# All eight gather blocks directly behind gate and up, both scatter halves together

**Profile.** How to read it: one execution, slowest core, us unless ns; L and a number is a source line. 1 busy time by engine, 2 the same in 40 slices (tenths; PEclk the granted TensorE clock), 3 DMA queues, 4 the chain that set the end, 5 groups by cost and what they waited for, 6 DMA issues and landing times.

```text
span 1347.2 us, 17648 instructions
## 1 busy us (share of the span) xinstructions
PE 1314.3 (98%) x6157; PEld 637.3 (47%) x6158; DVE 614.4 (46%) x1354; ACT 290.3 (22%) x556; POOL 0.2 (0%) x4
## 2 busy tenths in 40 slices
PE   8999989999999999999999999899999999999996
PEld 7645543444434443444386455434434443444432
DVE  3456654334434444344464666433434344344435
ACT  3333211111111111111242342211111111111112
POOL 0000000000000000000000000000000000000000
PEclk9999999999999999999999999999999999999998
DMA  6733829999999999999747337499999999999994
GB/s 249 296 118 156 320 76 408 408 414 414 414 413 413 414 415 413 413 414 414 295 166 299 126 122 292 154 407 413 413 413 413 415 414 413 414 413 415 413 412 180
DMA packets 95900, 457.46 MB, mean 340 GB/s; under 512 B 6240, under 2 KB 6640, under 8 KB 76272
## 3 DMA queue, kind: packets, MB, share of 16 engines
q1 hardware_dynamic: 95248, 454.76, 84.3%
q10 hardware_dynamic: 608, 2.11, 0.4%
HBM read 455.79 MB, written 1.06 MB: 339 GB/s over the span
## 4 chain that ended last, share of the span: by engine, by line
PE 90%; DMA 4%; DVE 4%; ACT 1%; issue 1%; SPq 0%; DVEq 0%
PE ps L931 31%; PE ps L874 9%; PE ps L966 8%; PE psA L966 8%; PE psA L890 7%; PE ps L758 6%; PE ps L754 4%; PE psA L799 4%; DMA wbuf<-in_exp_w_up 3%; PE psA L820 2%; PE ps L890 2%; PE psA L946 2%; PE ps L714 1%; DMA stage<-in_w_in 1%; PE psA L899 1%
## 5 line engine op out<-in xcount | busy, mean ns | idle before, releaser
L931 PE MATMUL ps<-wbuf,XT 128*64 128x512 f32 x1024 | 230.7, 592 | 1.0 <-DMA wbuf<-in_exp_w_up 1.0
L931 PE MATMUL ps<-wbuf,misc 128*64 128x512 f32 x1024 | 230.7, 592 | 0.0
L1723 DVE SCALAR_TENSOR_TENSOR misc<-misc,ps 128x256 f32<-128x256 f32 x64 | 30.8, 481 | 379.0 <-ACT misc L1215 379.0
L931 PEld LDWEIGHTS ps<-wbuf,XT 128*64 128x64 f32 x1024 | 73.4, 137 | 147.7 <-issue 144.2
L931 PEld LDWEIGHTS ps<-wbuf,misc 128*64 128x64 f32 x1024 | 73.4, 137 | 146.5 <-issue 146.5
L874 PE MATMUL ps<-SelR,X 128*128 128x512 f32 x512 | 129.6, 405 | 1.5 <-DVE misc L1687 0.9
L1265 DVE TENSOR_TENSOR ACC<-ACC,psA 128x512 f32<-128x512 f32 x189 | 123.6, 681 | 1.4 <-DVE shift L1768 0.2
L966 PE MATMUL ps<-wbuf,misc 128*64 128x512 f32 x512 | 124.0, 605 | 0.0
L966 PE MATMUL psA<-wbuf,misc 128*64 128x512 f32 x512 | 120.7, 592 | 0.0
L890 PE MATMUL psA<-Y,SelT 128*128 128x512 f32 x384 | 116.6, 412 | 0.2 <-DVEq L1783 0.2
L1215 ACT ACTIVATE misc<-ps 128x256 f32<-128x256 f32 x64 | 24.6, 385 | 410.2 <-PE ps L931 410.2
(11 more groups left out here) (284 smaller groups left out, 1125.7 us busy)
## 6 DMA issues: line engine op xcount, KB each, us to landing
wbuf<-in_exp_w_gate SPq DMA_DIRECT2D x128, 1024.0 KB, 15.2
wbuf<-in_exp_w_up SPq DMA_DIRECT2D x128, 1024.0 KB, 18.3
wbuf<-in_exp_w_down SPq DMA_DIRECT2D x64, 2048.0 KB, 16.5
stage<-in_w_in SPq DMA_DIRECT2D x12, 2048.0 KB, 8.3
stage<-in_w_out SPq DMA_DIRECT2D x8, 1024.0 KB, 6.7
rowp<-in_rows SPq DMA_DIRECT2D x4, 1024.0 KB, 7.4
stage<-in_w_in SPq DMA_DIRECT2D x2, 1024.0 KB, 5.9
rowp<-decay_rows ACTq DMA_DIRECT2D x4, 512.0 KB, 9.6
```

Source lines behind the costliest of these rows:

```text
L931: mm = pe.matmul(ps[0][64 * e:64 * e + CAP, :], XG[k][:, CAP * (2 * p + e):CAP * (2 * p + e + 1)], wgu[b][:, e, :, k, :], start=(k == 0), ...
L1723: dve.scalar_tensor_tensor(Hh, HS, gslot, ps[0][:, F:2 * F], ALU.mult, ALU.mult)\
```

**Old kernel.**

- median of 3 runs: 1349.73 us (1348.7 to 1350.34)
- profiled execution: 1348.95 us, span 1347.2 us
- PE busy: 1314.3 us (98%)
- DVE busy: 614.4 us (46%)
- ACT busy: 290.3 us (22%)
- HBM traffic: 455.79 MB read, 339 GB/s over the span
- granted TensorE clock: 0.995
- chain of waits: PE 90%, DMA 4%, DVE 4%, ACT 1%

**Computes.**

```python
def body(acc, inp):
    tok, gate, e = inp
    xb = x_pad[tok]
    hb = jax.nn.silu(xb @ w_gate[e]) * (xb @ w_up[e])
    yb = (hb @ w_down[e]) * gate[:, None].astype(xb.dtype)
    return acc.at[tok].add(yb), None
...
shared = (jax.nn.silu(xf @ sh_gate) * (xf @ sh_up)) @ sh_down
return (acc[:T] + shared).reshape(B, S, D)
```

**Patch.** The gather of the pair runs as one range of eight blocks directly behind gate and up. The transposes follow, then both scatter halves. ScalarE and VectorE take their copies and adds in the same new order. No instruction is added or left out.

```diff
--- before.py
+++ after.py
@@ -935,7 +935,7 @@
                     ahead = p == 3 and not final
                     if ahead:
                         pe.wait_ge(S.sel_ready, o + 2)
-                        gather(o + 1, range(KD // 2))
+                        gather(o + 1, range(KD))
                     elif not first:
                         scatter(g, b, g + 2, halves=(0,))
 
@@ -948,7 +948,6 @@
                     mm.then_inc(S.ht_tr, 1)
                     if ahead:
                         scatter(g, b, g + 2, halves=(0,))
-                        gather(o + 1, range(KD // 2, KD))
                     if not first:
                         scatter(g, b, g + 2, halves=(1,))
                     pe.wait_ge(S.ht_done, g + 2)
@@ -1214,14 +1213,10 @@
                     act.wait_ge(S.h_done, g + 1)
                     act.activation(HS, ps[0][:, 0:F], ACT.Silu).then_inc(S.silu_done, 1)
                     if ahead:
-                        gathered_bank(o + 1, 0)
-                        gathered_bank(o + 1, 2)
+                        for k in range(0, KD, 2):
+                            gathered_bank(o + 1, k)
                     act.wait_ge(S.ht_tr, g + 2)
                     copy(HT, ps[7][:, 0:T].rearrange("p (k s) -> p k s", k=2)).then_inc(S.ht_done, 1)
-                    if ahead:
-                        gathered_bank(o + 1, 4)
-                        gathered_bank(o + 1, 6)
-
                     if not (opening and p == 0):
                         act.wait_ge(S.sc_done, 4 * g + 4)
                     for n, s in enumerate((slice(0, 512), slice(512, D))):
@@ -1723,12 +1718,9 @@
                     dve.scalar_tensor_tensor(Hh, HS, gslot, ps[0][:, F:2 * F], ALU.mult, ALU.mult)\
                        .then_inc(S.h_done, 1)
                     if p == 3 and not final:
-                        gathered_bank(o + 1, 1)
-                        gathered_bank(o + 1, 3)
-                        add_rows(g, halves=(0,))
-                        gathered_bank(o + 1, 5)
-                        gathered_bank(o + 1, 7)
-                        add_rows(g, halves=(1,))
+                        for k in range(1, KD, 2):
+                            gathered_bank(o + 1, k)
+                        add_rows(g)
                     elif not (opening and p == 0):
                         add_rows(g)
                     if p < 3 or not final:
```

**Forecast.** TensorE was taken to bound the kernel, the weight stream just behind. 0.14 + 0.2 = 0.34 us per gathering pair, 14 times 4.8 us, less about 1.0, kept down to 3.5: 1353.2 us, between 1350.0 and 1356.0.

**Outcome.** About level: a run takes 0.28% more time than it did.

The changed kernel takes 1352.79 us, the median of nine runs (1352.43 to 1354.06), against 1349.39 us before in the same comparison: 3.4 us more, ratio 1.0028 with a 95% interval of 1.0018 to 1.0038. It is slower by a little more than a quarter of a per cent. The profiled execution has a span of 1350.7 us against 1347.2 us.

The account below looks back on a forecast made before the run.

Parts of the forecast that it names:

- The longer gather: In each gathering pair, the last four gather blocks take 3.96 us at VectorE's bank pace where they took 3.82: +0.14 us.
- The last scatter block: At the pair's end, its bank waits for the first block's add behind the last gather copy, exposing its weight load: +0.2 us.
- The multiplication: Over the expert loops, +0.34 us in seven gathering pairs of each of two layers: 14 x 0.34 = 4.8 us.
- What comes back: At the layer ends, a slower TensorE finds its weights there, so about 1.0 us of the loss returns.
- The reduction to 3.5 us: On the whole kernel's time, the rest was kept down to 3.5 us, as the waits may move a little.
- The way to the other side: Whole kernel: add without stall, 2 us gather cost offset by weight waits or fewer switches; 1349.5 us; within 0.2% had 0.38.

**Why the prediction was right.**

The forecast was 1353.2 us, in a range from 1350.0 to 1356.0, with slower by over 0.2% the likeliest at 0.55. Measured were 1352.79 us, 3.4 us over the kernel before.

The main cause is that TensorE, which bounds the loop, waits in two places for a PSUM bank (the memory that matmuls write into) that VectorE has yet to empty: at the odd blocks of the long gather, and at the last scatter block. Together they make the octet 60.11 us instead of 59.75, in 14 gathering octets (seven in each of two layers) 5.0 us, of which the weight stream absorbs 1.4.

- The longer gather. The forecast took it to run at VectorE's pace of 1.98 us for two blocks once the pause between its halves is gone, +0.14 us. In the changed kernel VectorE's copies stand 1.98 and 1.99 us apart, and the eight blocks take 8.01 us where the halves took 7.86, +0.15 us. This step was right. With the odd blocks of the changed kernel spread over two banks the same gather took 7.70 us and the kernel 1349.67 us, so the cause is the bank, not the matmuls or their weights. The Trainium skill, "Perfetto Trace Analysis", section "Optimizing Tensor Performance", says that independent groups should rotate through PSUM banks so that the emptying of one overlaps the matmuls of the next. The trace agrees, and adds that two banks overlap without being enough in a long run: 0.92 us of matmuls stand against a copy of 0.69 us and the hand-overs around it.

- The last scatter block. The forecast had the bank of the first block come free just as TensorE gets to the last one, so that the weight load is no longer done ahead, for about 0.2 us. The block takes 0.67 us instead of 0.47, and the idle time before its weight load ends with the first block's add. The forecast laid this to that add standing behind the last gather copy on VectorE. The trace doesn't bear that part out: before the change the add stood behind a gather copy too, and it begins 0.84 us after the scatter matmuls in both kernels. What differs is that the two scatter halves now follow each other, so that the bank is wanted 1.40 us after the first block and its weight load can begin after 1.58. No run here has the halves together without a copy ahead of them, so this rests on the trace. With this block in another bank, and nothing else changed, the scatter half took 0.92 us instead of 1.14, the octet 59.90 us and the kernel 1350.26 us.

- The multiplication. 14 octets times 0.34 us was forecast, 14 times 0.36 came. Nothing else in the octet moved: the transposes (0.23 us) and the first scatter half (0.93) cost the same in the new place.

- What comes back. The forecast had about 1.0 us, from the two idle times of 0.64 and 0.32 us that the trace gives for the matmuls at the layer ends. Here the size was off: read start to start, the last gate and up stages took 7.83 and 7.50 us and now take 6.96 and 6.97, so 1.4 us came back. The idle time that the profile prints, 0.64 and 0.32 us, is less than what the waits cost, since the modelled ends of the matmuls before them reach into the wait: a half of gate and up is recorded with 3.60 us, while the next begins 3.43 or 3.44 us after its start where nothing waits.

- The reduction to 3.5 us. The terms gave 4.8 - 1.0 = 3.8 us, and 0.3 was taken off for no cause that a row showed. That the end is so close (3.4) is in part luck. The octets cost 0.2 us more than forecast and the absorption was 0.4 us more, so the terms by themselves stood 0.4 us over the measured change, and the 0.3 taken off covered most of that.

- The way to the other side, that the add fits in without a stall or that fewer switches between kinds of matmul give time back, did not come about: the stall is in the trace and the stages behind the gather have kept their lengths.

The weight stream works both ways. With a third bank for the gather and a bank of its own for the last scatter block together, the octet fell to 59.61 us, 0.14 under the kernel before. That would be 2.0 us, but the waits for weights grew from 1.4 to 2.6 us, and the kernel took 1349.03 us, not told apart from before (ratio 0.9996, 0.9987 to 1.0005). And with matmuls added to the old order that made its octet 59.95 us, 2.8 us in 14 octets, the kernel took 1350.43 us, 0.95 more, with no wait for weights left. The 1.4 us isn't a store that is used up first, though: with only the last scatter block in another bank the loop was 2.1 us longer than before, and 0.8 us of waits was still there in its profiled execution, so 0.6 us was absorbed. The windows of the profile show this stream at 413 GB/s through the expert loop, its engines' busy share at 1.02. The Trainium skill, "HBM Reference", section "Specifications (TRN2)", states about 425 GB/s for a core that streams alone, bounded by its 16 DMA engines; the trace is a little below it.

What stays open: by what rule the weight stream divides a small gain or loss. Each size of a wait is from one execution, and the kernel before alone spreads from 1348.15 to 1351.98 us over 35 executions. With the octet at 59.61 us all of the gain had been expected back; the run shows 1.2 of 2.0 us.

**What to carry to other kernels.**

Work put between two halves of a long matmul sequence can be what lets the banks be emptied. Before moving it, compare the producer's two blocks (2 x 0.92 us here) with the consumer's copy-to-copy time in a stretch that already runs without a pause (1.98 us here), and compare how soon a bank is wanted again (1.40 us here) with the time until it is emptied (1.58 us here). Where a weight stream runs just behind the loop, part of a loss is absorbed and part of a gain is given back: read that reserve start to start at the end of the loop. It is a bound on what a loss gets back: losses of 5.0 and 2.8 us got all of 1.4 us, one of 2.1 us got 0.6.

**What the runs showed that was not expected.**

The padding, two bf16 matmuls (512 and 256 columns) ahead of each gather of the old order, cost the octet 0.20 us, where eight such 512-column matmuls in a row take 1.90 us in the trace of the changed kernel, 0.24 each, and 0.36 had been expected of both. The records have the second begin 0.23 us after the first and the gather's first 0.03 us after the second. One thing differs that may bear on it: the weight load at this seam, exposed after gate and up, is now a bf16 one of 0.10 us and no longer one of 0.19. No run here tells what share that has.

The third bank for the gather's odd blocks took 0.31 us off the gather and not 0.4. The even blocks 2, 4 and 6 in its trace still show a weight load that idles 0.20 us behind ScalarE's copy, though the blocks stay 0.92 to 0.95 us apart.
